# A feed-forward block in two phases: the up projection by seven block products, the down product over the full K

### What does this kernel compute?

```python
D_MODEL, D_FF, CONV_W, DEPTH = 1024, 2816, 3, 2

def conv_ffn(x, gain, w_up, cw, cb, w_down, past_rows):     # w_up 1024 x 5632, w_down 2816 x 1024
    T = x.shape[1]
    up = rms_norm(x, gain) @ w_up
    ext = jnp.concatenate([past_rows, up], axis=1)
    conv = cb + sum(cw[j] * ext[:, j:j + T] for j in range(CONV_W))
    out = (jax.nn.silu(conv[..., :D_FF]) * conv[..., D_FF:]) @ w_down
    return out, ext[:, ext.shape[1] - (CONV_W - 1):]
```

### What does the change do?

The feed-forward block becomes two phases. In the up phase a unit's weight slice is a 2x2 array of 512x128 blocks (A11, A12: the u half; A21, A22: the g half) and the activations are 2x2 blocks of 512x544 (b11 and so on). Seven products of sums of blocks replace the eight products of blocks (Strassen's scheme in Winograd's form); each is 24 matmuls of 272 columns. The sums of activation blocks are built once per layer by VectorE and GpSimd, the four sums of weight blocks per unit by GpSimd. ScalarE and VectorE split seven 512-column weight blocks per unit, and combine the products while taking them out of PSUM. The gated block goes to DRAM (`gated`), and the residual `x` is kept in DRAM meanwhile. The down phase reloads the gated blocks and takes 88 steps a layer, each of 12 or 14 matmuls of 512 columns that accumulate in PSUM over all 22 blocks; `x` is added once. Some normalisation work around the layers' borders moves. The core of the diff:

```diff
@@ tiles
-FW = 1110
...
-TG = [352, 352, 384]
-T0 = [0, 352, 704]
+HK = KT // 2
+HT = NTOK // 2
+GT = HT // 2
+NP = 7
+NSTEP = 4 * NFT
...
+        b11, t1, b21, t3 = (Pair(n, act_hi_at + i * TB_SIZE, HK * HT) for i, n in enumerate(("b11", "t1", "b21", "t3")))
...
+        t2, t4, b22 = (Pair(n, phase0 + i * TB_SIZE, HK * HT) for i, n in enumerate(("t2", "t4", "b22")))
+        TB = [b11, t1, t2, b21, t3, t4, b22]
...
+        T_FROM = [b11.lo_f, t4.lo_f, t4.lo_f, b21_sum, t3.lo_f, t4.lo_f, b22.lo_f]
...
+            act.activation(TB[i].hi[:, :, :], T_FROM[i][:, :, :], ACT.Copy).then_inc(t_hi, 1)
...
+            dve.tensor_tensor(TB[i].lo[:, :, :], T_FROM[i][:, :, :], TB[i].hi_f[:, :, :], ALU.subtract).then_inc(t_lo, 1)
...
@@ weight blocks
+        A11, A12 = w_raw[:, 0:HK, 0:P], w_raw[:, HK:KT, 0:P]
+        A21, A22 = w_raw[:, 0:HK, P:UW], w_raw[:, HK:KT, P:UW]
+        W_FROM = [A11, sum_x[:, :, :], sum_y[:, :, :], A12, A21, A22, sum_y[:, :, :]]
+        W_SUM = [0, 1, 2, 0, 3, 0, 4]
...
+        def act_w(act, V, i, first=False):
+            if i == 0:
+                act.wait_ge(wa_ld, 32 * V + 32)
+            if W_SUM[i]:
+                act.wait_ge(sum_ok, 4 * V + W_SUM[i])
+            if not first:
+                act.wait_ge(prod, NP * V + (i + 1 - NP))
+            act.activation(wa_hi[i][:, :, :], W_FROM[i], ACT.Copy).then_inc(wa_h, 1)
...
+        def dve_w(dve, V, i):
+            dve.wait_ge(wa_h, NP * V + (i + 1))
+            dve.tensor_tensor(wa_lo[i][:, :, :], W_FROM[i], wa_hi[i][:, :, :].bitcast(F32), ALU.subtract).then_inc(wa_l, 1)
...
+        def pool_sum(pool, V, n, first=False):
+            if n == 1:
+                pool.wait_ge(wa_ld, 32 * V + 32)
+                if not first:
+                    pool.wait_ge(wa_l, NP * V - 5)
+                out, a, b, op = sum_x[:, :, :], A21, A22, ALU.add
+            elif n == 2:
+                pool.wait_ge(sum_ok, 4 * V + 1)
+                if not first:
+                    pool.wait_ge(wa_l, NP * V)
+                out, a, b, op = sum_y[:, :, :], sum_x[:, :, :], A11, ALU.subtract
+            elif n == 3:
+                out, a, b, op = A21, A11, A21, ALU.subtract
+            else:
+                pool.wait_ge(wa_l, NP * V + 3)
+                out, a, b, op = sum_y[:, :, :], A12, sum_y[:, :, :], ALU.subtract
+            pool.tensor_tensor(out, a, b, op).then_inc(sum_ok, 1)
...
@@ products of a unit
+        ACC = [0, 4, 2, 0, 2, 6, 4]
+        OPENS = [True, True, True, False, False, True, False]
...
+        def pe_product(pe, l, U, i, first):
+            pe.wait_ge(wa_l, NP * U + (i + 1))
+            if first:
+                pe.wait_ge(t_lo, NP * l + i + 1)
+            if i == 3:
+                pe.wait_ge(head_ok, 2 * U + 1)
+            elif i == 4:
+                pe.wait_ge(part_ok, NPART * U + PART_P2)
+            elif i == 6:
+                pe.wait_ge(part_ok, NPART * U + PART_C22)
...
+            for g in range(2):
+                for k in range(HK):
+                    cols = slice(g * GT, (g + 1) * GT)
+                    last = mm3(pe, ps[:, ACC[i] + g, 0:GT], wa_hi[i][:, k, :], wa_lo[i][:, k, :], TB[i].hi[:, k, cols],
+                               TB[i].lo[:, k, cols], OPENS[i] and k == 0, k == HK - 1, skip_group_check=True)
+            last.then_inc(prod, 1)
...
+            act.activation(pp1[:, :, :], acc(0), ACT.Copy).then_inc(head_ok, 1)
...
+            act.activation(left_cols(0), acc(3), ACT.Copy).then_inc(head_ok, 1)
...
+            dve.tensor_tensor(pp2[:, :, :], pp1[:, :, :], acc(2), ALU.add).then_inc(part_ok, 1)
...
+            dve.tensor_tensor(pp3[:, :, :], pp1[:, :, :], acc(4), ALU.add).then_inc(part_ok, 1)
...
+            dve.tensor_tensor(right_cols(1), pp3[:, :, :], acc(1), ALU.add).then_inc(part_ok, 1)
...
+            dve.tensor_tensor(left_cols(1), pp3[:, :, :], acc(5), ALU.add).then_inc(part_ok, 1)
...
+            dve.tensor_tensor(right_cols(0), pp2[:, :, :], acc(6), ALU.add).then_inc(part_ok, 1)
...
@@ down product, one step
+            act.activation(gh[e][:, :], gt[k][:, 512 * i:512 * i + 512], ACT.Copy)
...
+            act.activation(dh[e][:, :], d_raw[s % 4][:, :], ACT.Copy).then_inc(st_hi, 1)
...
+            dve.tensor_tensor(gl[e][:, :], gt[k][:, 512 * i:512 * i + 512], gh[e][:, :].bitcast(F32), ALU.subtract)
...
+            dve.tensor_tensor(dl[e][:, :], d_raw[s % 4][:, :], dh[e][:, :].bitcast(F32), ALU.subtract).then_inc(st_lo, 1)
...
+                if b == 4:
+                    last = mm2(pe, ps[:, bank, :], gs[e][:, :], dh[e][:, :], dl[e][:, :], k == 0, k == NFT - 1)
+                else:
+                    rows = slice(b * P, (b + 1) * P)
+                    last = mm3(pe, ps[:, bank, :], gh[e][:, rows], gl[e][:, rows], dh[e][:, :], dl[e][:, :], k == 0, k == NFT - 1)
...
@@ order of the engines in a unit of the up projection
+            with pool.Fori(0, NFT - 2) as u:
+                for n in range(1, 4):
+                    pool_sum(pool, u + (V + 2), n)
+                store(u)
+                pool_sum(pool, u + (V + 2), 4)
...
+            with sp.Fori(0, NFT - 1) as u:
+                sp.wait_ge(wa_l, u * NP + (NP * NFT * l + 6))
+                sp.wait_ge(sum_ok, u * 4 + (4 * NFT * l + 4))
+                raw(u + 1)
...
+            def unit(u, last=False):
+                U = u + V
+                act_mid(act, l, u - 1, 0)
+                act_w(act, U, 6)
+                act_p1(act, l, U, False)
+                if not last:
+                    act_w(act, U + 1, 0)
+                act_silu(act, U - 1)
+                if not last:
+                    act_w(act, U + 1, 1)
+                    act_w(act, U + 1, 2)
+                act_c11(act, U, False)
...
+                    for i in (3, 4, 5):
+                        act_w(act, U + 1, i)
+                act_mid(act, l, u, 1)
...
+            def unit(u, last=False, second=False):
+                U = u + V
+                dve_c12(dve, U - 1)
+                dve_taps(dve, l, u - 1, 1)
+                dve_taps(dve, l, u - 1, 0)
+                dve_w(dve, U, 6)
+                dve_p2(dve, U)
+                if not last:
+                    dve_w(dve, U + 1, 0)
+                dve_gate(dve, U - 1, second and l == 0)
+                if not last:
+                    dve_w(dve, U + 1, 1)
+                    dve_w(dve, U + 1, 2)
+                    dve_w(dve, U + 1, 3)
+                dve_p3(dve, U)
+                dve_c22(dve, U)
...
+                    dve_w(dve, U + 1, 4)
+                dve_c21(dve, U)
...
+                    dve_w(dve, U + 1, 5)
```

More of the change, by code:

```diff
@@ L247, in build @@
         assert r.at <= x_at + 17408
[L250 to L261, removed]
@@ L262, in build, with __init__ @@
-        g_lo = r("g_lo", [P, 2, SEQ], F32R)
+        class Pair:
+            def __init__(self, name, at, cols):
+                half = size([P, cols])
+                self.at = at
+                self.hi = sb_at(name + "_hi", [P, HK, cols // HK], at, F32R)
+                self.lo = sb_at(name + "_lo", [P, HK, cols // HK], at + half, F32R)
+                self.hi_f = self.hi[:, :, :].bitcast(F32)
+                self.lo_f = sb_at(name + "_sum", [P, HK, cols // HK], at + half, F32)
+        TB_SIZE = 2 * size([P, HK, HT])
@@ L263, in build, with w_slot @@
         past_t = r("past_t", [P, NB, 2, 2 * NFT])
         tail_p = r("tail_p", [P, 2, 2 * NFT])
-        tail_s = r("tail_s", [P, NB, 2, 2 * NFT])
         rows_st = r("rows_st", [P, 7, P])
+        WS = size([P, HK, P])
+        half_w = size([P, KT, UW])
+        def w_slot(i):
+            return half_w + i * WS if i < 4 else (i - 4) * WS
+        wa_hi = [sb_at(f"wa_hi{i}", [P, HK, P], w_hi_at + w_slot(i), F32R) for i in range(NP)]
+        wa_lo = [sb_at(f"wa_lo{i}", [P, HK, P], w_hi_at + 2 * half_w + w_slot(i), F32R) for i in range(NP)]
@@ new lines, in build @@
+        sum_x = sb_at("sum_x", [P, HK, P], w_hi_at + 3 * WS)
+        sum_y = sb_at("sum_y", [P, HK, P], w_hi_at + 2 * half_w + 3 * WS)
+        r = Region(x_at)
+        up = [r("up_u", [P, 2 + NTOK]), r("up_g", [P, 2 + NTOK])]
+        cv = [r("cv_u", [P, NTOK]), r("cv_g", [P, NTOK])]
+        g_out = r("g_out", [P, NTOK])
+        ext = [r("ext_u", [P, NB, EXT]), r("ext_g", [P, NB, EXT])]
+        pp1, pp2, pp3 = (r(n, [P, 2, GT]) for n in ("pp1", "pp2", "pp3"))
+        assert r.at <= x_at + size([P, NT, D])
@@ new lines, in build @@
+        G_PAIR = [b11, t1, t2, b21, t3, t4]
+        gt = [sb_at(f"gt{k}", [P, NTOK], G_PAIR[k // 4].at + k % 4 * size([P, NTOK])) for k in range(NFT)]
+        DRING = 5
+        r = Region(t4.at + 2 * size([P, NTOK]))
+        gh, gl, dh, dl = [], [], [], []
+        for e in range(DRING):
+            at = [w_hi_at + w_slot(2 * e), w_hi_at + 2 * half_w + w_slot(2 * e),
+                  w_hi_at + w_slot(2 * e + 1), w_hi_at + 2 * half_w + w_slot(2 * e + 1)]
```

(310 more changed lines are left out.)

622 lines of the change are left out of this document (236 added, 386 removed).

### Where does the old version spend its time?

One profiled execution on the slowest core, in us unless ns is written; L12 is line 12 of the kernel. 1 busy time (PEld: TensorE's weight loads), 2 busy tenths in 40 slices (PEclk: granted clock), 3 DMA queues, 4 the chain that ended last, 5 costly groups with the idle time before them and its releaser, 6 DMA issues.

```text
span 2939.4 us, 55654 instructions
## 1 busy us (share of the span) xinstructions
PE 2839.9 (97%) x22376; PEld 2588.7 (88%) x22376; DVE 1753.7 (60%) x2686; ACT 1108.2 (38%) x2058; POOL 89.9 (3%) x154
## 2 busy tenths in 40 slices
PE   6999999999999999999998999999999999999999
PEld 6998899999999999888996666667999999999998
DVE  4324345777777777733115777774257777777776
ACT  5362243222223222525225777773242222223322
POOL 0000000000000000000010000000000000000000
PEclk9999999999999999999999999999999999999999
DMA  4121211111111111222457777765111111111112
GB/s 150 50 67 65 88 30 37 45 51 53 43 43 43 43 43 43 103 72 82 136 157 238 238 238 244 249 225 201 40 36 43 43 43 43 43 43 43 48 45 74
DMA packets 190181, 265.92 MB, mean 90 GB/s; under 512 B 9704, under 2 KB 138238, under 8 KB 190028
## 3 DMA queue, kind: packets, MB, share of 16 engines
q1 hardware_dynamic: 164464, 197.75, 20.7%
q0 software_dynamic: 16224, 57.26, 6.0%
q10 hardware_dynamic: 9340, 8.66, 1.0%
HBM read 235.95 MB, written 27.68 MB: 90 GB/s over the span
## 4 chain that ended last, share of the span: by engine, by line
PE 91%; ACT 4%; DVE 2%; issue 1%; DMA 1%; SPq 0%; ACTq 0%; POOL 0%; DVEq 0%
PE ps L361 24%; PE ps L363 24%; PE ps L362 24%; PE ps L486 2%; PE ps L1340 2%; PE ps L1348 2%; PE ps L1268 2%; PE ps L1280 2%; PE ps L1366 2%; PE ps L1312 2%; PE ps L370 1%; PE ps L371 1%; ACT k_t L1422 1%; PE ps L1645 1%; ACT bp_s L1461 1%
## 5 line engine op out<-in xcount | busy, mean ns | idle before, releaser
L361 PE MATMUL ps<-ff_hi,w_hi 128*128 128x352 f32 (+1 forms) x2112 | 691.7, 327 | 1.6 <-DVE ff_lo L523 1.6
L363 PE MATMUL ps<-ff_hi,w_lo 128*128 128x352 f32 (+1 forms) x2112 | 690.7, 327 | 0.0
L362 PE MATMUL ps<-ff_lo,w_hi 128*128 128x352 f32 (+1 forms) x2112 | 690.4, 327 | 0.0
L2106 DVE TENSOR_TENSOR x<-x,ps 128x512 f32<-128x512 f32 x640 | 436.2, 688 | 246.6 <-PE ps L363 246.4
L361 PE MATMUL ps<-w_hi,act_hi 128*128 128x256 f32 x1600 | 460.0, 288 | 6.2 <-ACT v_all L723 1.7
L363 PE MATMUL ps<-w_hi,act_lo 128*128 128x256 f32 x1600 | 453.1, 283 | 0.0
L362 PE MATMUL ps<-w_lo,act_hi 128*128 128x256 f32 x1600 | 452.9, 283 | 0.0
L361 PEld LDWEIGHTS ps<-ff_hi,w_hi 128*128 128x128 f32 x2112 | 398.3, 189 | 3.5 <-DVE ff_lo L523 1.9
L362 PEld LDWEIGHTS ps<-ff_lo,w_hi 128*128 128x128 f32 x2112 | 399.0, 189 | 1.6
L363 PEld LDWEIGHTS ps<-ff_hi,w_lo 128*128 128x128 f32 x2112 | 397.9, 188 | 0.0
L361 PEld LDWEIGHTS ps<-w_hi,act_hi 128*128 128x128 f32 x1600 | 304.5, 190 | 16.9 <-issue 10.1
(11 more groups left out here) (339 smaller groups left out, 3982.8 us busy)
## 6 DMA issues: line engine op xcount, KB each, us to landing
pk_raw<-in_cache_sb_k_dram SPq DMA_DIRECT2D x128, 384.0 KB, 3.6
w_raw<-in_w_up_dram SPq DMA_DIRECT2D x88, 512.0 KB, 5.0
d_raw<-in_w_down_dram POOLq DMA_DIRECT2D x44, 512.0 KB, 3.5
pv_hi<-in_cache_sb_v_dram SPq DMA_DIRECT2D x32, 384.0 KB, 4.1
pv_lo<-in_cache_sb_v_dram SPq DMA_DIRECT2D x32, 384.0 KB, 4.2
pv_raw<-in_cache_sb_v_dram SPq DMA_DIRECT2D x32, 384.0 KB, 4.3
pv_own<-in_cache_sb_v_dram SPq DMA_DIRECT2D x32, 384.0 KB, 4.5
w_raw<-in_w_in_b_dram SPq DMA_DIRECT2D x20, 512.0 KB, 4.8
```

The source lines that it names most:

```text
L361: pe.matmul(out, ahi, bhi, start=first, stop=False, **kw)
L362: pe.matmul(out, ahi, blo, start=False, stop=False, **kw)
L363: return pe.matmul(out, alo, bhi, start=False, stop=last, **kw)
L2106: dve.tensor_tensor(xs, xs, ps[:, DN_BANK[(2 * t + c) % 4], :], ALU.add).then_inc(dn_ev, 1)
```

### How long did it take before?

| | before |
|---|---|
| time, median of 3 (range) | 2936.99 us (2935.27 to 2940.82) |
| span of the profiled execution | 2939.4 us |
| PE busy, DVE, ACT, POOL | 2839.9 us (97%), 1753.7 (60%), 1108.2 (38%), 89.9 (3%) |
| chain that ended last | PE 91%, ACT 4%, DVE 2%, issue 1%, DMA 1% |
| mean granted clock of TensorE | 0.988 |

### Faster or slower?

New time over old: 0.984, so faster.

The changed kernel takes 2887.8 us (median of 4, 2884.0 to 2899.0) against 2938.3 us: ratio 0.984, 95% interval 0.982 to 0.986. It is faster by 1.6%, clear of the noise: about 47 us by the ratio (50 us by the medians), two thirds of the 70 us that were forecast.

What follows compares the result with a forecast made beforehand. The prediction took TensorE to set the time in the feed-forward stages: 2937 us before, less 115 for the up projection, plus 20 for the layers' entries and 25 for stalls, gives 2867 us, range 2825 to 2920.

Steps and rivals of the forecast that it cites:

- Saving of 2.6 us a unit, 115 us in all: Up projection: seven products of 24 matmuls take 21.0 us a unit instead of 23.6, about 115 us over 44 units.
- The 0.012 us that the prediction gives a start beyond its columns: Feed-forward matmuls on TensorE: each start costs about 0.012 us beyond its columns, so narrower matmuls are hardly worse off.
- 25 us for stalls in the loop: Up-projection loop: VectorE's work fits, but its order, its waits for products and GpSimd's sums beside it cost 25 us.
- The prediction's rival: Up-projection loop: GpSimd's sums fully hold VectorE up, 23.7 us a unit, kernel near 2955 us; chance one in ten.
- the 16.5 that the prediction names: Up-projection loop: VectorE's splits, adds, taps, gate and small copies take about 16.5 us a unit, against 21.0 available.
- 10 us a layer for the entry: Each layer's start: TensorE waits while seven operand pairs are built before the first unit, 10 us a layer, 20 in all.
- The down product ... is neutral on TensorE: Down projection: it keeps its 52 matmuls of 512 columns per block, so TensorE's time there does not change.
- 45 us of costs: Costs set against the saving: 20 us for building operands at the layers' entries and 25 us for stalls.

### Why was the prediction right, and which terms were off?

**The main cause.** The kernel is faster because TensorE sets the feed-forward block and a unit of the up projection now has seven products instead of eight, at matmuls hardly less efficient. It keeps less than half of that gain, because TensorE now waits at two places of each layer where it did not wait before. The prediction said this in kind; its forecast (2867 us, 70 us faster) stands near the measured 2888 us because one cost that it budgeted was not there, and others were too small or missing.

**Saving of 2.6 us a unit, 115 us in all: right.** 272-column matmuls start 0.125 us apart, as worked out from those of 256 and 352 columns, so a unit of 168 takes 21.0 us against 23.6. (The 0.012 us that the prediction gives a start beyond its columns does not come from the line through its two spacings, which leaves 0.008; the 0.125 us does.) With one product of the seven run twice the kernel took 3014.9 us, 127 us more and slower than before: 2.9 us for each of 44 products, near 24 x 0.125 = 3.0 (a wait of 3.2 us in the first unit of each layer all but went with it). So nothing else in the change pays for the gain.

**25 us for stalls in the loop: the cost is zero.** Between 500 and 900 us TensorE is busy for 400.00 of 400 us. The prediction's rival, at one chance in ten, had GpSimd's four sums a unit hold VectorE up for their whole length, 4.8 us, and the gain gone. That danger was real, only its size was not enough. GpSimd's sums do hold VectorE up: the gate takes 2382 ns where it took 1292 before, and VectorE needs 350.5 us for 19 units, 18.4 us each instead of the 16.5 that the prediction names (its terms add up to 16.3). About 15.3 of them are VectorE's own work (343.6 us in the same stretch with the sums moved to VectorE, less 52.4 for the sums) and 3.1 are held. But 21.0 were free. The Trainium skill, page "SBUF — State Buffer", section "SBUF: two separate sides", says that a VectorE operation with two SBUF inputs and a GpSimd operation that reads SBUF shut each other out for a whole instruction. The trace agrees: at the entry a VectorE sum that started 1.7 us after a GpSimd sum of 6.28 us took 6.89 us, and ended 2.3 us behind GpSimd's, near the 2.43 us that it takes alone; and with the weight sums moved to VectorE the gate is back at 1284 ns. That move left the time where it was (ratio to before 0.984 in both cases): in the loop GpSimd takes from VectorE about as much time as it saves it.

**10 us a layer for the entry: too small by half.** The transposes of the entry take 22.7 us (18.5 before), since TensorE waits 3.8 us for ScalarE's last evictions; the up phase of either layer takes 479.0 us where 22 x 21.03 = 462.6 are matmuls. That is about 20 us a layer. Of the 16.4 us in the up phase, 8.2 are waits in the first unit, 5.0 for `t_lo` and 3.2 for `up_g`. A good part of them comes from the same lock, here on the path: a VectorE sum of 2176 columns takes 6.89 us beside GpSimd's sum of 6.28, and 2.43 us alone. With GpSimd's two long sums given to VectorE the kernel took 2870.4 us, 0.6% less, each up phase 8 us less, and these waits were 3.2 us a layer. What sets the rest of them is not shown. Part of the cost is the clock: the granted clock is near half (1.2 GHz) after TensorE's wait at the end of the transposes and around the next one, 0.54 from 444.6 to 450 us and 0.53 from 456 to 462; from 445 to 491 us its mean is 0.84, against 0.94 in the same stage before (441 to 491 us).

**"The down product ... is neutral on TensorE": this step failed.** The matmuls are the same, 0.227 us apart, but the prediction priced only them and not their supply. The residual, kept in DRAM during the up phase, is reloaded, 4.5 MB, in the same queue ahead of the pieces of `w_down` that the next steps need, while the DMA engines were already full (share 0.99 from 935 to 947 us). One such piece then took 21.05 us to land instead of 2.7, at most four steps of about 3 us were loaded ahead, and TensorE stood for 11.7 us. TensorE's timeline shows what followed, two matmuls before the wait and three after it:

```profile
961.25 0.39 PE L407 MATMUL ps<-dl,gh 128*128 128x512 f32 x1
961.47 0.39 PE L408 MATMUL ps<-dh,gl 128*128 128x512 f32 x1
973.55 0.79 PE L406 MATMUL ps<-dh,gh 128*128 128x512 f32 x1 [11.69 <-DVE dl L2224]
...
975.00 0.63 PE L406 MATMUL ps<-dh,gh 128*128 128x512 f32 x1
975.43 0.63 PE L407 MATMUL ps<-dl,gh 128*128 128x512 f32 x1
```

The granted clock is 0.50 from 973.5 to 978.6 us, its lower level (1.2 GHz); the starts lie 0.43 us apart, and it takes 5 us until they are 0.23 apart again. The first down phase takes 274.3 us where 22 x 52 x 0.227 = 259.7 are matmuls. With the reload in nine pieces over nine later steps the kernel took 2862.4 us (ratio to before 0.975), 25 us less, and TensorE had no wait left between the first and the last step. So the one reload at that place cost the waits; whether its size or its time mattered is not separated, since both were changed together.

**The sum.** Between the two profiled executions (2939.4 and 2886.1 us) the terms are: -115 for the matmuls, +41 at the two entries, +27 in the two down phases (14.6 and 12.3 us above their matmuls), some -10 because the blocks of the kernel before lost about 5 us each over their matmuls too (785.1 us for 779.7 in layer 0), and about +4 at the border of the layers and at both ends. That is -53, and the spans are 53.3 us apart; the runs together give 47 to 50. That the forecast missed by only 21 us is luck in part: 45 us of costs were forecast and about 62 came, but 25 of the 45 were put where nothing was lost, and the down phases, put at nothing, lost 27.

### What carries over to other kernels?

When one long, even loop is cut into phases, price what crosses the cut as carefully as the loop: operands to build before the first unit, and data to bring back. In a queue that also feeds a pipeline, a bulk load needs a place: cut into pieces and put where the steps load less, it cost nothing here (the two were tried only together). Work given to GpSimd to relieve VectorE relieved it by about nothing in the loop here, where both read SBUF with two inputs: look at the mean durations of VectorE's operations beside it before counting the gain.

### What did the runs show of the hardware?

GpSimd's sum or difference of two 128x512 f32 blocks took 1.27 to 1.34 us where no two-input operation of VectorE ran beside it (422.7 to 426.6 us), 1.3 to 2.1 us in the mean in the loop, and up to 3.5 us at the entry; VectorE's takes 0.68 to 0.69 us. Not only two-input operations of VectorE grew: a copy of 128x16 elements that takes 0.17 us took 1.08 us in the mean just beside GpSimd's sums, and 0.17 again without them.

With the reload of the residual spread over nine steps, the DMA engines ran at a share of 0.92 to 0.99, 326 to 348 GB/s, from 950 to 1000 us without a wait of TensorE.
